# Queries and keys of a mixer as seven block products, with weight sums on VectorE and modulation passes spread between merges

### What is the reference?

```python
mod = jax.nn.silu(cvec) @ w_mod_l + b_mod_l
sh1, sc1, g1, sh2, sc2, g2 = jnp.split(mod, 6, axis=-1)
h = x * (1.0 + sc1) + sh1
qa, ka, va, qb, kb, vb, qc, kc, vc = jnp.split(h @ w_in_l, _in_offsets(), axis=-1)
...
oa = _diff_out(_diff_attend(qa, ka, va, lam_v), a_subln_l, lam_init)
ob = _mha_attend(qb, kb, vb).reshape(b, t, BRANCH_W)
oc = _gqa_attend(qc, kc, vc).reshape(b, t, BRANCH_W)
...
ga, gb, gc = jnp.split(jax.nn.sigmoid(h @ w_gate_l + b_gate_l), N_BRANCH, axis=-1)
y = (ga * (oa @ w_br_l[0]) + gb * (ob @ w_br_l[1]) + gc * (oc @ w_br_l[2])) @ w_o_l
```

### What does the change do?

Queries and keys of the second mixer are made in four pairs of 128-column blocks (`TILE_PAIRS`, `TURNED_PAIRS`). Each pair takes seven products over half of K (four steps each) where it took four products over all of K (eight steps each). VectorE makes four sums of weights for a pair (`sum_turned`) and adds five of the seven products into the result (`add_turned`); ScalarE copies two, where it copied four. The token differences are those that the first mixer's gates used. The pieces of modulation come in another order (`MOD_ORDER`, `PROJECT_SLOTS`). The modulation passes are a generator now: one pass after each of the first seven merges of the first mixer, `PASSES[q]` = 1 after each `add_turned`, the rest after the last pair. The first group has accumulators of its own (`first_acc`), which TensorE sums after the third pair (`FIRST_SUMMED`).

```diff
-MOD_ORDER = ((2, 6, 0), (0, 0, 8))
+MOD_ORDER = ((4, 4, 0), (0, 0, 8))
 MOD_SUMS = ((4, 1), (5, 3))
+FIRST_SUMMED = 2
+PASSES = (1, 1, 1, 1)
...
-PROJECT_SLOTS = (0, 1, 2, 3, 4, 5) + 3 * (2, 3) + (0, 1) + 4 * (2, 3)
+PROJECT_SLOTS = (0, 1, 2, 3, 2, 3, 4, 5, 2, 3, 2, 3, 0, 1) + 4 * (2, 3)
...
+TILE_PAIRS = 2
+TURNED_PAIRS = 4
+TURNED_BANKS = (2, 3, 2, 4, 5, 0, 1)
...
+                    def turned_pair(q):
+
+                        for h in range(2):
+                            take("in", h)
+                        (a11, a12), (a21, a22) = turned_weights(layer, q)
+                        both, cross, far = turned_sums[q % 2]
+                        copied = AU.index(PU.index((1, 3, 0))) + 2 * q
+                        for o in range(SEVEN):
+                            if o == LOW_LOW:
+                                if q:
+                                    pe.wait_ge(a_copy, copied)
+                                weights, tokens = a11, lambda k: hT[:, k, early]
+                            elif o == CROSS:
+                                if q:
+                                    pe.wait_ge(v_turn, turned_adds(q - 1, CROSS))
+                                pe.wait_ge(g_turn, SUMS * q + 2)
+                                weights, tokens = cross, lambda k: token_row(layer, 0, 1, k)
...
+                            for k in range(STEPS):
+                                last = mm(ps[:, TURNED_BANKS[o], 0:320], weights[:, k, :], tokens(k), k == 0 and o != HIGH_LOW, k == STEPS - 1,
+                                          frees=k < STEPS - 1, skip_group_check=o in (LOW_LOW, HIGH_LOW))
+                            last.then_inc(pe_acc, 1)
...
+                            if turned(c):
+                                for q in range(TILE_PAIRS * (c - 3), TILE_PAIRS * (c - 2)):
+                                    turned_pair(q)
+                                    if q == FIRST_SUMMED:
+                                        sum_partials(1 + (layer == 0), first_acc)
...
                         if br == 1:
-                            modulation_partials()
+                            for q in range(TURNED_PAIRS):
+                                for o in (CROSS, DOWN, ACROSS, LATE, HIGH_HIGH):
+                                    add_turned(q, o)
+                                    partials(PASSES[q])
+                                if q + 2 < TURNED_PAIRS:
+                                    sum_turned(q + 2)
+                            partials(4 * KB)
                             gate_sums(1, 0)
...
+                    def sum_turned(q):
+
+                        for i in turned_pieces(layer, q):
+                            dve.wait_ge(full[slot_of(layer, i)], 16 * loads_by(layer, i))
+                        if q >= 2:
+                            dve.wait_ge(pe_acc, turned_no(q - 2, HIGH_HIGH))
+                        (a11, a12), (a21, a22) = turned_weights(layer, q)
+                        both, cross, far = turned_sums[q % 2]
+                        ch.step(V_.tensor_tensor(both, a21, a22, ALU.add), g_turn)
+                        ch.step(V_.tensor_tensor(cross, both, a11, ALU.subtract), g_turn)
+                        ch.step(V_.tensor_tensor(a21, a11, a21, ALU.subtract), g_turn)
+                        ch.step(V_.tensor_tensor(far, a12, cross, ALU.subtract), g_turn)
...
+                    def modulation_passes():
...
+                            if n == KB:
+                                dve.wait_ge(pe_mod, 4 if layer == 0 else 1)
+                            acc = first_acc if n < KB else [mod_acc[:, v] for v in range(2)]
+                            yield from add_partials(i, pieces[i][1][2], acc)
...
+                    def add_turned(q, o):
+
+                        dve.wait_ge(pe_acc, turned_no(q, o))
+                        if o == CROSS:
+                            dve.wait_ge(a_copy, AU.index(PU.index((1, 3, 0))) + 2 * q + 1)
+                        got = ps[:, TURNED_BANKS[o], 0:320]
+                        _, second, third_, fourth = turned_quarters(q)
+                        scale = HD ** -0.5 if q < TILE_PAIRS else 1.0
+                        for out, acc, sign in {CROSS: ((fourth, fourth, 1.0),), DOWN: ((third_, fourth, 1.0),),
+                                               ACROSS: ((second, fourth, 1.0), (fourth, third_, 1.0)), LATE: ((second, second, 1.0),),
+                                               HIGH_HIGH: ((third_, third_, -1.0),)}[o]:
+                            ch.step(V_.scalar_tensor_tensor(out, got, sign * scale, acc, ALU.mult, ALU.add), v_turn)
...
                             if br == 0:
                                 ch.step(V_.scalar_tensor_tensor(g, g, 1.0, src, ALU.add, ALU.mult), v_z)
+                                if m < KB - 1:
+                                    partials(1)
+                                if m in (1, 3):
+                                    sum_turned(m // 2)
```

More of the change, by code:

```diff
@@ L322, in turned @@
     return c in (3, 4)
+TILE_PAIRS = 2
+TURNED_PAIRS = 4
+TURNED_BANKS = (2, 3, 2, 4, 5, 0, 1)
 def units(c):
-    return 8 if turned(c) else NT
+    return 2 * TILE_PAIRS if turned(c) else NT
 def lat(i):
@@ L435, in build_kernel @@
         part_sum = area(26624, 512).rearrange("p (k n) -> p k n", k=4)
+        first_acc = [area(5632, 2048), area(8704, 2048)]
         cross_sum = sb("cross_sum", [128, 4, 128])
+        turned_sums = [[a.rearrange("p (k n) -> p k n", k=4) for a in (area(13824, 512), area(14336, 512), area(17664, 512))],
+                       [cross_sum[:], tmpA.rearrange("p (k n) -> p k n", k=4), tmpB.rearrange("p (k n) -> p k n", k=4)]]
         cexp = area(18176, KB * 32).rearrange("p (k n) -> p k n", k=KB)
@@ L595, in build_kernel @@
         v_order, pe_ht, a_ht = sem("expert_order_ready"), sem("expert_hidden_transposed"), sem("expert_hiddenT_kept")
-        v_sum, g_gated = sem("outputs_summed"), sem("outputs_gated")
+        v_turn, g_turn = sem("turned_products_added"), sem("turned_weights_summed")
         v_gain, g_x = sem("gain_applied"), sem("offset_added")
@@ L645, in upto, with turned_pieces, pieces_index, turned_weights @@
                         done[0] += 1
+        def turned_pieces(layer, q):
+            return [pieces_index(layer, ("in", 3 + q // TILE_PAIRS, h)) for h in range(2)]
+        def pieces_index(layer, what):
+            return STREAM[layer].index((layer, what))
+        def turned_weights(layer, q):
+            b = 2 * (q % TILE_PAIRS)
+            tiles = [slot_at(slot_of(layer, i)).rearrange("p (k n) -> p k n", k=4) for i in turned_pieces(layer, q)]
+            return [[w[:, :, 128 * m:128 * m + 128] for w in tiles] for m in (b, b + 1)]
+        def turned_quarters(q):
+            b, both = 2 * (q % TILE_PAIRS), (QT, KT)[q // TILE_PAIRS]
+            return (both[:, b, early], both[:, b, late], both[:, b + 1, early], both[:, b + 1, late])
+        def turned_no(q, o):
+            return PU.index((1, 3, 0)) + SEVEN * q + o + 1
+        def turned_adds(q, o):
+            return ADDS * q + (0, 1, 1, 2, 4, 5, 6)[o]
+        def acc_no(i):
+            return i + 1 + (SEVEN * TURNED_PAIRS - 2 * units(3) if PU[i][1] >= 5 and PU[i][0] else 0)
         class Chain:
@@ L1101, in _ @@
                                     token_sum(1, j)
-                            i = PU.index((br, c, CTX))
+                            i = PU.index((br, c, 0 if turned(c) else CTX))
                             typ = CHUNK_TYPE[c]
                             if typ == "k" and turned(c):
-                                pool.wait_ge(a_copy, AU.index(PU.index((br, c, units(c) - 1))) + 1)
+                                pool.wait_ge(v_turn, turned_adds(TURNED_PAIRS - 1, HIGH_HIGH))
                                 pool.dma_start(OUT["bk"][layer].rearrange("p (b t) -> p b t", b=4), KT[:, :, LTOK:TOK]).then_inc(new_k_out, 16)
@@ L1237, in mod_piece, with sum_partials @@
                             n_mod[0] += 1
-                    def sum_partials(g):
+                    def sum_partials(g, acc):
                         pe.wait_ge(v_freed, KB * g)
@@ L1245, in sum_partials @@
                             for j in range(STRIPS):
-                                last = nc.tensor.matmul(ps[32 * j:32 * j + 32, 6, :], unit_col[:, v, :], mod_acc[:, v, 512 * j:512 * j + 512],
+                                last = nc.tensor.matmul(ps[32 * j:32 * j + 32, 6, :], unit_col[:, v, :], acc[v][:, 512 * j:512 * j + 512],
                                                         start=v == 0, stop=v == 1)
@@ L1322, in first_units @@
                         used(1 if h else 1 + KB // 2)
+                    def turned_pair(q):
[14 more added lines that the diff above has]
+                                weights, tokens = cross, lambda k: token_row(layer, 0, 1, k)
+                            elif o == HIGH_LOW:
+                                pe.wait_ge(a_copy, copied + 1)
```

(83 more changed lines are left out.)

### What did one profiled run look like?

The page is one execution under the profiler, slowest core; times in us unless marked ns, Lnnn a source line. Parts: engine busy times, 40 slices in busy tenths (PEclk is TensorE's granted clock), DMA queues, the critical chain, the costliest instruction groups (busy, mean ns, idle before and its releaser), DMA issues. The chain is left out here.

```text
span 2139.2 us, 25339 instructions
## 1 busy us (share of the span) xinstructions
PE 2008.6 (94%) x9546; PEld 1174.7 (55%) x9546; DVE 1294.9 (61%) x2031; ACT 515.4 (24%) x1007; POOL 239.4 (11%) x250
## 2 busy tenths in 40 slices
PE   7999999999999999699899999999999999969996
PEld 3457766566467754344244676656755676434432
DVE  2747748575456665756444574776744665876664
ACT  2114401143124400122130342003402342012221
POOL 1000020421110000100120002031101000010003
PEclk9999999999999999899999999999999999989997
DMA  7621046311120071689781111552111105238996
GB/s 290 239 115 40 21 143 236 124 55 44 40 82 21 28 283 77 248 340 368 256 276 43 64 40 64 203 175 87 48 62 41 43 21 223 102 138 319 384 358 187
DMA packets 62682, 317.00 MB, mean 148 GB/s; under 512 B 14824, under 2 KB 15280, under 8 KB 34272
## 3 DMA queue, kind: packets, MB, share of 16 engines
q1 hardware_dynamic: 32688, 232.41, 28.9%
q0 software_dynamic: 13136, 53.64, 7.7%
q10 hardware_dynamic: 16736, 29.32, 3.8%
HBM read 286.70 MB, written 27.07 MB: 147 GB/s over the span
## 5 line engine op out<-in xcount | busy, mean ns | idle before, releaser
L1217 PE MATMUL ps<-ring,hT 128*128 128x512 f32 (+1 forms) x960 | 388.0, 559 | 3.8 <-DVE hT L2190 2.0
L1217 PE MATMUL ps<-ring,zT 128*128 128x512 f32 (+2 forms) x992 | 318.0, 600 | 2.0 <-ACT zT L2093 2.0
L1217 PE MATMUL ps<-R,ring 128*128 128x512 f32 (+2 forms) x1024 | 292.4, 437 | 6.3 <-DVE zT L2520 3.5
L1217 PEld LDWEIGHTS ps<-ring,hT 128*128 128x128 f32 x960 | 179.3, 191 | 186.9 <-issue 176.9
L1217 PE MATMUL ps<-hT,ring 128*128 128x320 f32 x896 | 260.5, 436 | 0.0
L1217 PEld LDWEIGHTS ps<-R,ring 128*128 128x128 f32 x1024 | 161.9, 191 | 118.0 <-issue 92.8
L1217 PEld LDWEIGHTS ps<-ring,zT 128*128 128x128 f32 (+2 forms) x992 | 121.7, 156 | 149.3 <-issue 146.7
L1217 PEld LDWEIGHTS ps<-hT,ring 128*128 128x128 f32 x896 | 164.8, 190 | 65.2 <-issue 2.6
L2370 DVE SCALAR_TENSOR_TENSOR R<-ring,cs,R 128x2048 f32<-128x2048 f32 x70 | 173.3, 2476 | 6.2 <-DMA ring<-in_wall 3.4
L2025 ACT COPY R<-ps 128x512 f32<-128x512 f32 (+2 forms) x170 | 96.4, 567 | 273.1 <-PE ps L1506 255.6
L1445 PE MATMUL ps<-R 64*128 64x128 f32 (+2 forms) x992 | 123.2, 374 | 5.8 <-ACT R L1896 2.5
(11 more groups left out here) (335 smaller groups left out, 2467.9 us busy)
## 6 DMA issues: line engine op xcount, KB each, us to landing
ring<-in_wall SPq DMA_DIRECT2D x188, 1024.0 KB, 7.3
hT<-in_wall SPq DMA_DIRECT2D x20, 1024.0 KB, 8.1
y_all<-R ACTq DMA_DIRECT2D x27, 512.0 KB
R<-in_wall SPq DMA_DIRECT2D x10, 1024.0 KB, 8.3
R<-in_rows POOLq DMA_DIRECT2D x2, 4096.0 KB, 17.5
R<-mrows POOLq DMA_DIRECT2D x16, 512.0 KB, 21.5
R<-in_x ACTq DMA_DIRECT2D x10, 512.0 KB, 8.7
h_rows<-R ACTq DMA_DIRECT2D x10, 512.0 KB, 2.6
```

What stands on the lines that cost most here:

```text
L1217: ins = nc.tensor.matmul(out, w, m, start=start, stop=stop, **kw)
```

### What were the times without the change?

| | before |
|---|---|
| time, median of 3 (lowest to highest) | 2138.92 us (2136.42 to 2140.46) |
| the profiled execution: time, span | 2141.0 us, 2139.2 us |
| TensorE busy | 2008.6 us (94%) |
| VectorE busy | 1294.9 us (61%) |
| ScalarE busy | 515.4 us (24%) |
| GpSimd busy | 239.4 us (11%) |
| TensorE granted clock, mean | 0.983 |

### What happened to the run time?

New time over old: 1.0036, so close to no change.

The kernel got slower: 2148.96 us, median of 6 runs (2143.48 to 2150.46), against 2139.69 us before on the same chip; ratio 1.0036, 95% interval 1.0025 to 1.0048. By the ratio that is some 8 us; the two medians lie 9.3 us apart.

The account below looks back on a forecast made before the run. TensorE was taken as the limit in the second mixer's projection: 8.7 us a layer fall away, about 4.5 are given back, leaving 4.2, or about 8.5 us over two layers. Predicted 2130.0 us, range 2122 to 2138.

Parts of the forecast that it names:

- What falls away: TensorE, second mixer's queries and keys: 16 products of 0.54 us fewer a layer, 8.7 us, or 17.3 us over two layers.
- The wait in the fourth pair: TensorE waits an estimated 3 us for the fourth pair's weight sums, which stand behind VectorE's seventeenth pass.
- The wait for the second partial sum: TensorE's second partial sum may wait another 1 to 2 us, as the last passes run beside GpSimd's token sums.
- VectorE's work in the stage: Second mixer's projection: VectorE's total stays near 77 us, while the stage shrinks to 98 us.
- the passes and additions of a pair: VectorE's 5 passes and 6 additions for one pair take about 15 us, against 15.1 us of TensorE products.
- The last passes beside GpSimd: VectorE's last passes run beside GpSimd's token sums, where two took 7.25 us; second partial sum delayed 1 to 2 us.
- The merges: First mixer's merges, where VectorE waits 3.5 us of every 4.33, have room for seven passes and half the weight sums.
- The way to the other side: Additions behind passes waiting for pieces in two ring slots hold TensorE over 10 us a layer; about 2143 us; slower 0.10.

### Why was the prediction wrong?

The prediction was 2130 us, faster by 9; the kernel became slower, 2148.96 us and ratio 1.0036. The main cause: VectorE's last modulation pass ends 5.69 us after TensorE needs it for the second partial sum, and that sum then takes 3.35 us for 1.92, some 7.1 us a layer. Two things of about the same weight make the pass so late. A first partial sum that TensorE does only after all of the third pair keeps VectorE idle for 10.74 us in the middle of its list; and GpSimd's token sums, which run beside the last six passes, stretch them from 14.26 to 20.46 us. With the first sum moved four products earlier the kernel took 2133.52 us (ratio 0.9968 to the kernel before), with the token sums held back alone 2135.24 us (0.9982), with both 2128.15 us (0.9954): either one alone makes the change a gain.

- What falls away: 16 products a layer at 0.54 us, 8.7 us, all on TensorE's path. Right. With the sum moved and GpSimd's token sums held back as well, TensorE had no wait left in the stage, and it took 98.74 us for 107.35 before.
- The wait in the fourth pair, behind the seventeenth pass and the weight sums: estimated at 3 us, measured 2.55 us. Right.
- The wait for the second partial sum: estimated at 1 to 2 us. This is the term that failed: 5.69 us, and the sum behind it ran 3.35 us for 1.92, since the clock granted after the idle time was 0.50, 1.2 of 2.4 GHz. It is 7.1 us a layer in place of 1 to 2. The prediction saw the wait of the seventeenth pass and priced it only where TensorE first meets it, in the fourth pair. But all that VectorE has queued behind the wait is late too: its last pass ends 98.8 us after the first product of the stage, where it ended 89.1 us after it before, and TensorE is ready for the sum after 93.1 us in place of 98.5. The slack before, 9.4 us (passes done at 390.9, the sum at 400.3), was used up from both sides.
- VectorE's work in the stage: put near 77 us, measured 81.04 us up to the second sum (77.99 before). So of the 9.7 us by which its last pass comes later, 3 us are work and 6.6 us more idle time: 2.9 us more at the first sum (10.74 for 7.85) and 4.9 us before the first pair's products (3.44 and 1.44), less 1.5 us for a piece of weights that no longer holds VectorE. With 8.5 us of early passes left out, TensorE's waits stayed at 2.54 and 6.01 us. The prediction gave VectorE 15 us for the passes and additions of a pair, which leaves out the four weight sums behind each of the first two pairs (2.87 us, 323.42 to 326.29); those of the third pair lie ahead of the idle stretch and cost nothing, those of the fourth behind it.
- The last passes beside GpSimd: named rightly as a cost, but taken into the 1 to 2 us; it is the second part of the cause. Six passes took 20.46 us; with the token sums held until they were done, 14.26 us, and TensorE then did not wait for the second sum at all. The price was there before the change as well, 25.34 us for eight passes, but then slack paid it.
- The merges: said to take passes and half of the weight sums for nothing. They cost TensorE 1.16 us in the first layer. Timeline of the kernel after, VectorE, then TensorE:

```profile
278.81 1.10 DVE L2476 TENSOR_TENSOR R<-ring 128x512 f32<-128x512 f32 x1
...
289.83 0.69 DVE L2476 TENSOR_TENSOR cross_sum<-ring 128x512 f32<-128x512 f32 x1
```

```profile
284.22 8.92 PE L1258 MATMUL ps<-R,ring 128*128 128x512 f32 x32 [0.69 <-DVE zT L2660]
293.61 8.92 PE L1258 MATMUL ps<-R,ring 128*128 128x512 f32 x32 [0.47 <-DVE zT L2660]
```

The first four weight sums take 1.10 us each, beside GpSimd's sums of bias and mask (274.51 to 283.90), and the later ones 0.69. But the second merge with four sums is late as well: a pass and four sums together fill 5.25 us (287.44 to 292.69), where a merge of the kernel before left VectorE 3.5 us free. Over all merges the work fits; in these two it does not.

- The way to the other side that the prediction named, with a chance of 0.10 for slower: additions behind passes that wait for pieces of weights hold TensorE for over 10 us a layer, and the time is about 2143 us. TensorE did lose about that much, but not in that way: in the stage after the change VectorE waited for products and sums of TensorE and for no piece. A piece held it only once the sum was moved, for 4.26 us.

The stage of the first layer grew by 1.7 us, so 10.4 us were given back of the 8.65 that fell away: 2.55 + 5.69 + 1.43 us, and some 0.7 us that are left over. The prediction had 4.5.

What stays open: the two stages (1.73 and 1.62 us) and the merges before them (1.16 and 1.09 us) explain 5.6 us of the 8.0 us between the two profiled executions. Between the stages, from the first gate product of the first layer (411.44 after, 409.16 before) to the second layer's first product in the stage (1353.92, 1345.36), the kernel after took 942.48 us and the kernel before 936.20. The kernels with the sum moved, with the token sums held, and with both took 937.81, 937.63 and 937.67 us there. They hold the same change, so some 4.7 us of that execution do not come with the block products as such; where they come from is open, as is why it was 2.2 us shorter behind the second stage. The kernel with both edits gained 0.46%, about 10 us, where two stages of 8.6 us would give 17. The merges take 2.2 us of that (1.0 and 1.2 us of waits), which leaves 15.0 us, and its profiled execution was 15.2 us shorter; but the two executions that were profiled lie on either side of their medians (2141.0 us for a median of 2139.16 before, 2125.79 for 2128.15 with both edits).

### What carries over to other kernels?

A wait in the middle of a serial engine's list delays everything queued behind it: follow it to the last item that another engine waits for, and compare that with the slack there, which a faster partner engine shrinks at the same time. When an engine that is waited for stands idle itself, look at what it waits for before cutting its work. Put the instruction that releases it just where its input becomes ready, and not at the end of a convenient block.

### What did the runs show of the hardware?

A pass of 2048 columns with two inputs from SBUF took 2.35 us alone. Of the last six passes after the change, the first three took 2.35 us each, and the three beside GpSimd's subtractions 4.86, 4.86 and 3.50 us (20.46 us for the six, against 14.26 with GpSimd held). GpSimd's subtraction of 128x1280 took 4.81 us beside the passes and 2.89 without. The Trainium skill, page "SBUF — State Buffer", section "Who interferes with whom", says that a VectorE instruction with two SBUF inputs contends with a GpSimd instruction that reads SBUF; the traces agree, with both sides slower here.

After 5.69 us of idle TensorE the granted clock was 0.50 (1.2 of 2.4 GHz, 402 to 404 us), and the sum took 3.35 us, while after the 2.37 us wait of the kernel with the sum moved it took 1.92 us at a granted clock of 1.00. After the 2.55 us wait in the fourth pair, the eight records behind it took 2.42 us after the change (granted clock 1.00) and 3.25 us with the token sums held (0.50 from 356 to 358 us): the same wait cost a slow stretch in one execution and none in the other.
